# Another order of the units of a hybrid trunk layer: pooling during the load, gate units and small blocks at the changes of heads, and prompt normalisers stored as rows

### What is the reference?

```python
xn = rms_norm(h, norm_w)
proj = xn @ w_in                       # 1024 -> 7176
u_a, z_a, q, k, v, o, z_b, i_pre, f_pre = jnp.split(proj, cuts, axis=-1)
pooled, pool_rows = causal_multiscale_pool(u_a, pool_prev, pos0)   # windows 2, 4, 8, 16
mixed = jnp.einsum('btgc,gcd->btgd', pooled.reshape(B, T, 4, 256), w_pool)
y_a = mixed * pool_scale * jax.nn.silu(z_a)
# 4 heads of 256; state C (256x256), normaliser n (256) and stabiliser m, chunk by chunk
state, ht = mlstm_run(qh, kh, vh, ig, lf)
    # C_new = decay * C + einsum('bhs,bhsd,bhse->bhde', w_end, k, v)
    # n_new = decay * n + einsum('bhs,bhsd->bhd', w_end, k)
y_b = hn * jax.nn.sigmoid(o) * jax.nn.silu(z_b)      # hn: ht normalised per head
y = jnp.concatenate([y_a, y_b], axis=-1) @ w_out     # 2048 -> 1024
return h + y, pool_rows, state                       # state n: (1, 8, 4, 256) for the prompts
```

### What does the change do?

No matmul of a projection is added or taken out. The order of the units is another one:

- The transposed sample history (`sprev`) of the first pooling group comes before the last query blocks of the load. Sum and difference of its two channel blocks stand between the gate steps on VectorE. TensorE runs other units between the gate steps.
- Of the `k` units of block 0, the last one is left to head 0. The pooling groups have `k` of row 1 before `o` and `z` of row 1, each without its last block.
- In the steps of a head the order is `o`, `z` for the next head (row by row, with block 4), then small `k` and `q`, then `q` and `k`. Units at steps 0 and 1 of a head are placed otherwise.
- The last unit of step 1 is run just before the sample output of the previous head. On ScalarE the sample output is evicted after the value and key chunk of the step.
- The prompt normaliser of each head was stored to HBM from one column of the state, 256 elements of 4 bytes. It is now copied to a small tile `nP` at each head; at the end one transpose makes rows of it, and one transfer stores 8 rows of 128.
- Weight loads are issued at other points; output weight 7 of head 3 waits only for the last `k` unit.

```diff
 def units_load(b):
-    return [("u", 0, b), ("u", 1, b), ("q", 0, b), ("q", 1, b)]
+    first = [("sprev", 0), ("sprev", 1)] if b == 3 else []
+    return [("u", 0, b), ("u", 1, b)] + first + [("q", 0, b), ("q", 1, b)]
...
+def head_units(h):
+
+    r = 2 * h + 2
+    oz = [[(x, r + dc, b) for x in ("o", "z")] for dc in range(2) for b in (0, 1, 2, 3, 4)]
+    kq4 = [(x, r + dc, 4) for x in ("k", "q") for dc in range(2)]
+    first = [(x, r + dc, b) for b in range(2 if h == 2 else 3) for x in ("q", "k") for dc in range(2)]
+    v3 = [("v3", ct) for ct in range(18)]
+    seq = oz[0] + oz[1] + oz[2] + oz[3] + oz[4] + oz[5] + oz[6] + oz[7] + oz[8] + oz[9] + kq4
+    steps = [seq[0:2], seq[2:4], seq[4:6], seq[6:8], seq[8:11], seq[11:13], seq[13:15], seq[15:17], seq[17:21], seq[21:24] + first[0:1]]
+    if h < 2:
+        return steps + [first[1:3], first[3:5], first[5:7], first[7:9], first[9:11]]
+    return steps + [first[1:3] + v3[0:2], first[3:5] + v3[2:4], first[5:7] + v3[4:6], first[7:8] + v3[6:11], v3[11:18]]
...
 def fill(h, t):
 
     if t == 0:
-        first = [("k", 2 * h + dc, 3) for dc in range(2)] if h > 0 else []
+        if h == 0:
+            return [("k", 0, 3)], [("k", 1, 3)]
         if h == 3:
-            return first, [("k", 6, 2), ("k", 7, 2)]
-        return first + [(x, 2 * h + 2 + dc, 4) for dc in range(2) for x in ("o", "z")], []
+            return [("k", 6, 2), ("k", 7, 2)], [("k", 6, 3), ("k", 7, 3)]
+        return [("k", 2 * h + 1, 2), ("k", 2 * h, 3)], [("k", 2 * h + 1, 3)]
     if t == 1:
+        if h == 0:
+            return [], [("o", 1, 3), ("z", 1, 3)]
         if h == 3:
-            return [("q", 6, 2), ("q", 7, 2), ("q", 6, 3)], [("q", 7, 3)]
-        return ([("q", 2 * h, 3)], [("q", 2 * h + 1, 3)]) if h > 0 else ([], [])
+            return [("q", 6, 2)], [("q", 7, 2), ("q", 6, 3), ("q", 7, 3)]
+        return [], [("q", 2 * h, 3), ("q", 2 * h + 1, 3)]
...
-            for cb in range(2):
-                dve_sum(dve, cb)
-                dve_pooled(dve, cb)
...
-                gates = [(g, b) for b in BL] if g < 2 else []
+                gates = [(g // 2, b) for b in (BL if g == 0 else BL[0:4])] if g != 1 else []
...
+        def dve_nP(dve, h):
+
+            dve.wait_ge(*is_free(("U", h, 16)))
+            dve.tensor_copy(out=nP[:, 2 * h:2 * h + 2].unsqueeze(2), in_=C_st[h % 2][:, :, 256:257]).then_inc(*tick("dve_nP", h))
+
+        def pe_pout(pe):
+            bank = pe_claim(pe, ("pout",))
+            pe.wait_ge(*due("dve_nP", 3))
+            pe.transpose(out=ps[0:8, bank, 0:128], in_=nP[:, :], identity=identf).then_inc(*tick("pe_pout"))
+
+        def act_pout(act):
+            act.wait_ge(*due("pe_pout"))
+            act.activation(out=nrow[:, :], in_=ps[0:8, bank_of[("pout",)], 0:128], func=AF.Copy).then_inc(*freed(("pout",)))
...
             pe_gates1(pe)
             ks = units_fm("k", 0)
-            pe_unit(pe, ks[0])
-            pe_unit(pe, ks[1])
+            for u in ks[0:3]:
+                pe_unit(pe, u)
             pe_gates2(pe)
-            pe_unit(pe, ks[2])
+            pe_unit(pe, ks[3])
+            pe_nT(pe)
+            us = units_u(1)
+            for u in us[0:3]:
+                pe_unit(pe, u)
             pe_gates3(pe)
-            pe_unit(pe, ks[3])
+            pe_unit(pe, us[3])
             pe_gates4(pe)
-            pe_unit(pe, ks[4])
-            pe_nT(pe)
-            for u in units_u(1) + units_c(0) + units_fm("oz", 0):
+            for u in us[4:] + units_c(0) + units_fm("oz", 0):
                 pe_unit(pe, u)
-            for u in units_u(2) + units_c(1) + units_fm("oz", 1):
+            for u in units_u(2) + units_c(1) + units_fm("k", 1)[0:4]:
                 pe_unit(pe, u)
-            for u in units_u(3) + units_c(2) + units_fm("k", 1) + units_c(3):
+            for u in units_u(3) + units_c(2) + units_fm("oz", 1)[0:8] + units_c(3):
                 pe_unit(pe, u)
...
-                if not fill_last(s) and t != 1:
-                    for u in after:
+                if not fill_last(s):
+                    for u in after[0:-1] if t == 1 else after:
                         pe_unit(pe, u)
...
                     if t2 == 16:
-                        if t == 1:
-                            for u in after:
-                                pe_unit(pe, u)
+                        pe_unit(pe, after[-1])
                         pe_H5(pe, h2, SC)
...
             dve_gates1(dve)
+            dve_sum(dve, 0)
+            dve_pooled(dve, 0)
             dve_gates2(dve)
+            dve_sum(dve, 1)
+            dve_pooled(dve, 1)
             dve_gates3(dve)
...
-                        load_wo(pool, 7)
...
+                if h == 3 and t == 1:
+                    pool.wait_ge(*due("pe_k", 7, 3))
+                    load_wo(pool, 7)
...
-                        sp.dma_start(out=n_prompt[h1].rearrange("(dc p o) -> p dc o", p=128, o=1), in_=C[:, :, 256:257], **NCD
-                                     ).then_inc(*land(f"Cout{h1 % 2}", h1))
...
-            for j in range(13, 17):
+            store_xo(sp, 13)
+            sp.wait_ge(*is_free(("pout",)))
+            sp.dma_start(out=n_prompt.rearrange("h (dc p) -> (h dc) p", p=128), in_=nrow[:, :]).then_inc(*land("smallout", "np"))
+            for j in range(14, 17):
                 store_xo(sp, j)
```

More of the change, by code:

```diff
@@ L161, in fill @@
         return [("out", t - 4, 0)], [("out", t - 4, 1)]
[L162 to L179, removed]
+    units = head_units(h)[t - 2]
+    n = (len(units) + 1) // 2 if h < 2 or t < 12 else 1
+    return units[0:n], units[n:]
 def fill_late(s):
@@ L214, in bank_table @@
         rotate(units_load(b), range(4))
-    rotate([("sprev", 0), ("sprev", 1), ("utok", 0)], range(4))
-    rotate(units_fm("k", 0) + [("nT",)], range(4))
+    rotate([("utok", 0)], range(4))
+    rotate(units_fm("k", 0)[0:4] + [("nT",)], range(4))
     rotate(units_u(1) + units_c(0) + units_fm("oz", 0), range(4))
-    rotate(units_u(2) + units_c(1) + units_fm("oz", 1), range(4))
-    rotate(units_u(3) + units_c(2) + units_fm("k", 1) + units_c(3), range(4))
+    rotate(units_u(2) + units_c(1) + units_fm("k", 1)[0:4], range(4))
+    rotate(units_u(3) + units_c(2) + units_fm("oz", 1)[0:8] + units_c(3), range(4))
     for s in range(NSTEP):
@@ L252, in bank_table @@
             rotate(after, range(2))
+    seq.append((("pout",), 7))
     for j in (15, 16):
@@ L340, in build_pass @@
         nnT = sb("nnT", [128, 2, 64])
+        nP = sb("nP", [128, 8])
+        nrow = sb("nrow", [8, 128])
         sn_tok = sb("sn_tok", [64, 256])
@@ L814, in oz_index @@
             h, dc = divmod(row, 2)
-            return 10 * h + (dc if b == 4 else 2 + 4 * dc + b)
+            return 10 * h + 5 * dc + b
         def act_oz(act, x, row, b):
@@ L910, in dve_pool @@
                         dve_pooled(dve, 2 * g + 3)
-                    if gates:
+                    if i < len(gates):
                         dve_gate_y(dve, *gates[i])
@@ L1112, in dve_U @@
                 if h >= 2:
-                    dve.wait_ge(*due(f"Cout{h % 2}", h - 2))
+                    dve.wait_ge(*due(f"Cout{h % 2}", "C", h - 2))
                 dve.tensor_copy(out=C[:], in_=ps[:, 4:6, 0:257]).then_inc(*freed(("U", h, ct)))
@@ L1302, in tensor_program @@
                         pe_gate(pe, 17)
-            for u in (("sprev", 0), ("sprev", 1), ("utok", 0)):
-                pe_unit(pe, u)
+            pe_unit(pe, ("utok", 0))
             pe_gates1(pe)
             ks = units_fm("k", 0)
-            pe_unit(pe, ks[0])
-            pe_unit(pe, ks[1])
+            for u in ks[0:3]:
+                pe_unit(pe, u)
             pe_gates2(pe)
-            pe_unit(pe, ks[2])
+            pe_unit(pe, ks[3])
[3 more added lines that the diff above has]
+                pe_unit(pe, u)
             pe_gates3(pe)
-            pe_unit(pe, ks[3])
+            pe_unit(pe, us[3])
             pe_gates4(pe)
-            pe_unit(pe, ks[4])
-            pe_nT(pe)
-            for u in units_u(1) + units_c(0) + units_fm("oz", 0):
+            for u in us[4:] + units_c(0) + units_fm("oz", 0):
                 pe_unit(pe, u)
-            for u in units_u(2) + units_c(1) + units_fm("oz", 1):
+            for u in units_u(2) + units_c(1) + units_fm("k", 1)[0:4]:
                 pe_unit(pe, u)
-            for u in units_u(3) + units_c(2) + units_fm("k", 1) + units_c(3):
+            for u in units_u(3) + units_c(2) + units_fm("oz", 1)[0:8] + units_c(3):
                 pe_unit(pe, u)
@@ L1354, in tensor_program @@
                     if t2 == 16:
-                        if t == 1:
-                            for u in after:
-                                pe_unit(pe, u)
+                        pe_unit(pe, after[-1])
                         pe_H5(pe, h2, SC)
+                if s == 1:
+                    pe_unit(pe, after[-1])
                 if fill_last(s):
@@ L1361, in tensor_program @@
                         pe_unit(pe, u)
```

(62 more changed lines are left out.)

### Where does the old version spend its time?

The page is one execution under the profiler, slowest core; times in us unless marked ns, Lnnn a source line. Parts: engine busy times, 40 slices in busy tenths (PEclk is TensorE's granted clock), DMA queues, the critical chain, the costliest instruction groups (busy, mean ns, idle before and its releaser), DMA issues.

```text
span 781.1 us, 15553 instructions; the slowest of 8 cores (768.5 to 781.1 us)
## 1 busy us (share of the span) xinstructions
PE 714.9 (92%) x4544; PEld 383.5 (49%) x4544; DVE 405.9 (52%) x945; ACT 330.1 (42%) x701; POOL 107.9 (14%) x255
## 2 busy tenths in 40 slices
PE   2889799999989899998999998899998689999995
PEld 1655354544534555555555554456663234444442
DVE  2872637345462356554566545465434346666653
ACT  3553233333322455555555555555554323343311
POOL 2440000000000111111111111111101101112120
PEclk9999999999998999999999998999999789999998
DMA  8997021023205222632673531834327866554474
GB/s 214 278 227 109 14 42 28 4 40 67 56 0 122 55 82 83 128 90 82 55 175 86 136 104 42 136 109 101 109 64 115 43 211 217 195 183 160 166 84 131
DMA packets 51889, 84.81 MB, mean 109 GB/s; under 512 B 5190, under 2 KB 40130, under 8 KB 51794
## 3 DMA queue, kind: packets, MB, share of 16 engines
q1 hardware_dynamic: 46338, 64.41, 28.9%
q0 software_dynamic: 5472, 19.42, 17.6%
HBM read 75.83 MB, written 27.85 MB: 133 GB/s over the span
## 4 chain that ended last, share of the span: by engine, by line
PE 81%; DMA 6%; DVE 5%; issue 4%; ACT 1%; POOL 1%; another core or an unknown queue 1%; DVEq 0%; SPq 0%; POOLq 0%; ACTq 0%
PE ps L676 42%; PE ps L1250 14%; PE ps L980 6%; DMA yT<-xp 4%; DMA wslot<-wo 2%; PE ps L1145 2%; PE ps L1149 2%; PE ps L961 2%; PE ps L696 2%; PE ps L1104 2%; PE ps L1096 2%; PE ps L1213 2%; PE ps L1094 1%; PE ps L1012 1%; PE ps L984 1%
## 5 line engine op out<-in xcount | busy, mean ns | idle before, releaser
L676 PE MATMUL ps<-xnT,wslot 128*128 128x512 bf16 (+2 forms) x1920 | 391.0, 353 | 9.1 <-ACT reg_a L792 4.9
L676 PEld LDWEIGHTS ps<-xnT,wslot 128*128 128x128 bf16 x1920 | 170.6, 99 | 174.9 <-issue 22.9
L1250 PE MATMUL ps<-wslot,yT 128*128 128x512 bf16 x560 | 125.5, 382 | 8.2 <-DMA wslot<-wo 7.6
L1189 POOL TENSOR_TENSOR stt<-stt,mhalf 128x1 f32<-128x1 f32 x68 | 37.8, 555 | 394.2 <-DVE stt L1182 387.3
L1250 PEld LDWEIGHTS ps<-wslot,yT 128*128 128x128 bf16 x560 | 54.1, 98 | 72.0 <-issue 10.7
L1171 DVE BATCH_NORM_STATS2 stt<-ps 128x6 f32<-128x256 f32 x68 | 29.2, 429 | 96.4 <-PE ps L1096 90.0
L1002 ACT ACTIVATE reg_a<-ps,EX 128x256 bf16<-128x256 bf16 (+1 forms) x68 | 32.5, 478 | 67.9 <-PE ps L984 67.9
L891 DVE SCALAR_TENSOR_TENSOR yT<-ps,cst,yT 128x512 bf16<-128x512 f32 (+1 forms) x40 | 26.4, 669 | 64.2 <-ACT yT L801 59.3
L980 PE MATMUL ps<-wslot,xnT 128*128 128x256 bf16 (+1 forms) x432 | 57.6, 278 | 1.0 <-ACT reg_t L826 0.9
L1266 DVE TENSOR_TENSOR xnT<-ps,xnT 128x512 f32<-128x512 f32 x34 | 23.3, 688 | 57.9 <-PE ps L1250 46.2
L980 PEld LDWEIGHTS ps<-wslot,xnT 128*128 128x128 bf16 (+1 forms) x432 | 42.0, 99 | 16.3 <-issue 2.0
(11 more groups left out here) (165 smaller groups left out, 798.4 us busy)
## 6 DMA issues: line engine op xcount, KB each, us to landing
reg_a<-sC SPq DMA_DIRECT2D x64, 256.0 KB, 4.1
C_sample<-reg_a SPq DMA_DIRECT2D x64, 256.0 KB, 2.6
wslot<-wi POOLq DMA_DIRECT2D x28, 512.0 KB, 9.3
yT<-xp SPq DMA_DIRECT2D x16, 512.0 KB, 12.7
xnT<-xp SPq DMA_DIRECT2D x16, 512.0 KB, 4.8
y_prompt<-xnT SPq DMA_DIRECT2D x16, 512.0 KB, 3.0
wslot<-wo POOLq DMA_DIRECT2D x8, 512.0 KB, 13.7
C_prompt<-reg_a SPq DMA_DIRECT2D x4, 256.0 KB, 9.1
```

The source lines that it names most:

```text
L676: ins = pe.matmul(out=ps[:, bank, 0:n], lhsT=wt[:, k, f0:f0 + 128], rhs=xnT[:, k, c0:c0 + n], start=(k == 0), stop=(k == 7))
L1189: pool.tensor_tensor(out=s[:, 11:12], in0=s[:, 10:11], in1=mhalf[:, :], op=ALU.pow).then_inc(*tick("pool_pow", i))
L1250: ins = pe.matmul(out=ps[:, bank, :], lhsT=yT[:, ic, c0:c0 + 128], rhs=wt[:, o0:o0 + 512], start=(ic == 0), stop=(ic == 15))
```

### How fast was the old version?

| | |
|---|---|
| time, median of 3 | 789.6 us (785.35 to 791.79) |
| profiled execution, its own time | 782.68 us |
| its span on the slowest core | 781.1 us |
| TensorE busy | 714.9 us (92%) |
| VectorE, ScalarE, GpSimd busy | 405.9, 330.1, 107.9 us |
| mean granted TensorE clock, this core | 0.970 |
| chain that ended last | PE 81%, DMA 6%, DVE 5%, issue 4% |

### Faster or slower?

The kernel now needs 3.0% less time.

The changed kernel takes 765.82 us (median) against 789.25 us for the kernel before on the same chip: a ratio of 0.970, 95% interval 0.964 to 0.975. In a second comparison the changed kernel took 764.83 us against 789.99 us, ratio 0.969 (0.964 to 0.973). The profiled execution took 763.58 us, with spans of 757.1 to 762.1 us (before: 782.68 us, 768.5 to 781.1 us). One of the four executions behind the first median took 796.1 us, with one group of four cores at a lower granted clock (down to 0.933), and such executions are left out of the ratios.

The account below looks back on a forecast made before the run. TensorE sets the time, busy for 714.9 of 781.1 us, so only waits and the half clock after them can be won. Gains of 2.5, 8, 8 and 9 us sum to 27.5, less 7: 770 us, range 760 to 781.

Parts of the forecast that it names:

- the largest, for the output weights: Change to head 3: without normaliser stores and with one weight load earlier, waits of 4.94 and 2.63 us shrink; about 9 us.
- the discount for new waits: Whole kernel: 7 us taken off the summed gains of 27.5 us for waits that come up elsewhere.
- what stands over the last window sums: 220 to 280 us: eight gate units instead of five key units cover the 4.07 us pooled-block wait; about 8 of 13 us.
- the one on heads 1 and 2: Changes to heads 1 and 2: a query unit over the first wait wins about 4 us each, 8 in all.
- The pooling during the load: 80 to 90 us: pooling pieces slipped between gate steps, more units over them; gain about 2.5 us, perhaps 2 to 3 new wait.

### Why was the prediction right, and which of its terms were not?

The forecast was 770 us with a range of 760 to 781 and a chance of 0.78 for faster by over 1%; the kernel went from 789.25 to 765.82 us. The direction and the range hold, and of the four terms the largest, for the output weights, holds in mechanism and size. Two others were right in their waits and too large, one gave nothing, and the discount for new waits was put in a lump. That the total came so near is partly luck: the lump of 7 us, for which no working was given, happened to match the 8 us of the term that gave nothing.

**The main cause is the store of the prompt normalisers.** Before, each head's normaliser left as 256 separate elements of 4 bytes. The store for head 2 was issued 8.6 us ahead of the loads of the last two output weights: in that stretch the slowest core's DMA was busy 0.97 of the time and moved 43 GB/s, and TensorE waited 7.6 us for the weights (5.5 to 9.3 us on six of eight cores). With one store of rows at the end the stretch where the output matmuls begin moves 170 GB/s at 0.66, output weights land in 7.9 us instead of 13.7, and no core waits. The output part, first to last output matmul, went from 155.35 to 146.1 us (medians of the cores). With the column stores put back into the changed kernel, and nothing else, it took 770.27 us, against 763.87 us on the same chip for the changed kernel with one weight load later, and waits of up to 10.4 us came back. With the late load kept and the new order of the pooling units in both, the row store took the output part from 154.45 to 146.25 us. The prediction gave about 9 us for the change to head 3, and 9.25 us is what the traces show. But it put a part of it to the earlier load of one output weight, and beside the row store that is worth nothing: with that load late again the kernel took 763.87 us and no core waited. Whether the earlier load helps while the small stores are there was not measured apart. The Trainium skill says on its page "DMA: Bandwidth & Descriptors", under "Rules for kernel authors", that a transfer with a strided last dimension is lowered to one descriptor per element. The trace agrees: there are 1080 packets under 512 bytes fewer, and four times 256 elements are 1024.

**The second cause is what stands over the last window sums.** Before, five key units stood between the last `u` units and the first mix matmul that needs the last pooled block, and TensorE waited 4.07 us, and the granted clock, the share of its full speed that TensorE was given, was 0.83 in the mean of that 20 us stretch. The prediction said that eight gate units in their place would cover the wait, for 8 us with two or three units more in head 0. The swap of these units alone, on the kernel before, shortened this part by 6.1 us and the time to a ratio of 0.992, with no wait there and a granted clock of 1.00. In the whole change the part is 10.4 us shorter, and 5.2 of those are three units (1.73 us each) that moved into the heads: so 5.2 us of gain. The waits that the prediction named did go: on the slowest core 4.07, 0.94 and 1.05 us became 0.55 and 0.17 us. What it left out is that a group that gives a unit away has less to cover its own waits: with four key units instead of five in the group ahead of it, TensorE waits 2.4 to 2.8 us there for the sample history of the next group, against 0.4 us with the swap alone. The difference is about the 1.73 us of the missing unit; no run shows that apart. The mechanism was right and the size was 8 for 5 to 6.

**The step that failed is the one on heads 1 and 2**, 4 us each. The prediction said that a query unit now stands over the wait for the masked scores, and so the wait and the half clock behind it would go. The first half is right: that wait (1.44 us) is gone. But the second wait in the same chain stayed. The first matmul of the sample product waited 1.14 and 1.19 us for ScalarE's copy of the values; now it needs a bank that ScalarE frees with the previous head's sample output, and TensorE waits 1.23 and 1.29 us for it. In both kernels ScalarE itself waits for GpSimd's statistics before it can evict that sample output (1.70 us before, 1.49 us now, at head 1), and before, the value copy stood right behind that eviction; so its new place did not shorten the chain. The clock falls again, and eight matmuls take 3.06 us at head 1, against 2.68 us before and 1.89 us at full clock. The new order also puts the small units of the samples next to each other in mid-head. There a unit takes 0.61 us, and the next one waits up to 0.94 us until ScalarE frees its bank; some 5.7 us of such waits came up over the three heads. With the whole order of the heads put back, the kernel took 762.91 us, against 763.87 us on the same chip for the changed kernel with one weight load later, and its heads took 358.85 us against 358.4 us in the changed kernel. The head order, by far the longest part of the diff, is worth nothing that these runs can tell from zero. The 7 us taken off for waits that come up elsewhere were for just this, but stood apart from the term that they cancelled.

**The pooling during the load** was to give 2.5 us net, after 2 to 3 us of new wait at the third gate step. The wait is 2.84 us, as forecast. The part from the first gate matmul to the first mix matmul got 2.45 us shorter, of which 1.73 us is the key unit that moved out, so about 0.7 us is gain; the start to the gates is 0.65 us shorter. This term was about 1.3 us instead of 2.5. One thing that it left out is on record: the second gate step now waits 0.87 us too, where it waited for nothing.

The sum, in medians of the eight cores: 9.25 for the output part, 5.2 for the pooling groups, 1.3 for the start, and 5.9 us longer heads of which 6.9 us are the moved units, so 1.0 more; 16.8 us in the traces, where the slowest cores differ by 19.0 us. The prediction's own terms came to 27.5, less 7. The measured medians differ by 23.4 us, more than the traces, since the profiled execution of the kernel before (782.68 us) was shorter than every timed one (785.35 to 791.79 us). So the 20.5 us of the forecast were some 4 us too many for the medians of the cores, 1.5 us too many for the slowest core and 3 us too few for the median times; what made the timed executions longer than the profiled one, no trace shows. On one chip, the kernel before with only the row store and the swap took 766.82 us, the whole change 764.83 us and the kernel before 789.99 us; so the two causes above hold 23.2 of 25.2 us. How much of that is the row store's alone the times don't say: put in last, beside all the rest, it was worth 6.4 us on a chip where the whole gain was some 17 us and the swap of units alone gave 4.7 us.

### What carries over to other kernels?

A store of 1 KB can hold the queues longer than a load of 512 KB does, if it goes out element by element (14.1 us to landing against 7.9 us here): look in the DMA rows for a busy share at low GB/s, and ask which load waits behind it. Collect such scraps in a tile, turn them into rows with one transpose, and store them where nothing is waited for. When a unit is put over a wait, follow the chain to the next wait behind it before you count the gain, look at what the unit covered where it stood before, and check that the units that are moved are longer than the eviction that frees their bank.

### What did the runs show of the hardware that was not expected?

- The wait behind the small stores does not meet all cores. In the kernel before, six cores waited 5.5 to 9.3 us for output weights and two not at all (first to last output 147.2 and 147.3 us); with the column stores put back, four waited 5.8 to 10.4 us and four 0.3 to 1.3 us. In the 20 us where the output matmuls begin the six waiting cores of the kernel before moved 41 to 48 GB/s at a DMA share of 0.56 to 0.97, and the two others 130 and 136 GB/s at 0.66 and 0.64. The slowest core sets the time, so it pays in full. What decides which cores are hit was not tried.
- The kernel before took 781.2 us in one comparison and 789.25 and 789.99 us in the two others, while the kernels with all or most of the change and the row store took 763 to 767 us in all of them. The gain thus varies (ratios of 0.969 to 0.977). That the small stores cause the spread of the kernel before fits this, but is not shown.
- The granted clock has two levels here, and a short wait reaches further than itself: in the kernel before, behind waits of 1.44 and 1.14 us at the change to head 1, eight matmuls took 2.68 us instead of 1.89. In the changed kernel the clock fell after the wait and not in it: TensorE was at work again from 359.86 us, after 1.23 us without work, and in windows of 0.5 us the granted clock is still 1.00 until 361.0, 0.50 from 361.5 to 364.5 and 1.00 again from 365.0. The Trainium skill's page "TensorE: Matmul & The Clock Gate", in Part 1, says that the gate knows half rate and full rate only. The trace agrees: the groups of eight take 1.89 us at full clock and 3.48 us at half, and the group of 3.06 us, which begins at 360.71 us, has the step inside it.
